# One layer of a hybrid decoder on one core: the order in which expert weights are reloaded

## The chip, the core and the metric

The kernel runs on one core of one Trainium2 chip. TensorE multiplies matrices, VectorE, ScalarE and GpSimd do the rest of the arithmetic, and SyncE issues the transfers of weights, which 16 DMA engines carry from device memory into the on-chip memory (SBUF). SyncE issues in order: a transfer that must wait for its buffer holds up every transfer behind it. The metric is the device time of one execution in microseconds (us), lower is better.

## The reference

One layer, 256 tokens, model width 1024, all in float32: an adaLN modulation, a token mixer (four differential-attention heads and eight block-sparse heads behind one input projection and one output projection), and a hierarchical mixture of experts. The last part is where the change lies:

```python
def hier_moe(h, w_group, b_group, w_expert, b_expert, w_gate, w_up, w_down):
    """h: (N, D). Top-1 group, then top-2 experts within that group."""
...
    gates = jnp.sum(jax.nn.one_hot(e_idx, N_EXPERTS, dtype=jnp.float32) * wts[..., None], axis=1)
...
    def expert(acc, prm):
        wg, wu, wd, gt = prm
        hid = jax.nn.silu(h @ wg) * (h @ wu)
        return acc + gt[:, None] * (hid @ wd), None

    out, _ = lax.scan(expert, jnp.zeros_like(h), (w_gate, w_up, w_down, gates.T))
    return out
```

There are 32 experts, each with w_gate and w_up of 1024 x 512 and w_down of 512 x 1024: 6 MB per expert, 192 MB in all, each byte of which is read once. Each token uses two experts.

## The kernel before

After the prologue (modulation, attention, output projection, router), which ends near 190 us, the kernel handles the experts in 16 **turns** (TURNS) of two experts each, the even one in the upper half of TensorE's output rows and the odd one in the lower half. For each turn it gathers up to 64 tokens (SLOTS) per expert by one-hot matmuls (L1502), multiplies them by w_gate and w_up (L1571), applies silu and the product, multiplies by w_down (L1586; L1601 in the last turn) and scatters the rows back into an accumulator that stays in PSUM (L1544).

A turn's weights come as 12 **pieces** of 1 MB, v = 0 to 11. Pieces 2u and 2u + 1 are the same sixth (u) of the even and the odd expert: 0 to 3 are w_gate, 4 to 7 w_up, 8 to 11 w_down. TensorE uses them in this order, a pair at a time. When a matmul has read a piece for the last time, it counts up unit_used for the even or the odd expert (L1575, L1590), and the piece's buffer is free.

There are 19 buffers. Every piece has a buffer among the 12 of the ring W. Seven pieces, TWO_HOMES = 0, 1, 2 and 8, 9, 10, 11, have a second one (V0 to V5 and Hn), in which pieces 8 to 11 lie in even turns (EVEN_OWN) and pieces 0, 1, 2 in odd turns (ODD_OWN). In the other turns they lie in W. So these seven can be loaded two turns ahead of the turn that last used the same buffer, while pieces 3 to 7 have one home and can be loaded only when the turn before has used them.

SyncE's program for the expert stage is first_pass (L392). It loads the 12 pieces of turn 0 and the seven two-home pieces of turn 1 as the prologue's buffers come free. Then come 173 reloads, whose order is written out by hand: load_unit (L386) waits until the piece that lies in the buffer has been used, and fetch (L367) issues the transfer (its DMA stands on L368). The reloads go in two phases. For turns 1 to 6 (RUN_AHEAD), a round takes v = 0 to 11 in the order in which the turn before uses them, two-home pieces for the turn after next, the others for the next. After the one-home pieces of turn 7, rounds 8 to 15 load all 12 pieces of one turn in the order of use.

TensorE's order within a turn n (L1622 to L1640) is: gather of n, transposes and preparation, scatter of n - 2, down projection of n - 1, then gate and up of n in four quarters (u = 0 to 3), each waiting for its two pieces (L1566). The tail behind the last gate/up is the last down projection and scatter, the final norm and the store.

Of the kernel before, what the change touches and what calls it, by code (L numbers as in the profile page):

```python
# [29 lines left out]
UPE = 6  # L30
UPT = 2 * UPE
SLOTS = 64
PASSES = SEQ // SLOTS
TURNS = N_EXPERTS // 2
LAST_TWO = TURNS // 2 - 1
ONEHOTS = 2 * TT + 1
EVEN_OWN = (8, 9, 10, 11)
ODD_OWN = (0, 1, 2)
TWO_HOMES = ODD_OWN + EVEN_OWN
RUN_AHEAD = 6  # L40


def prologue_units():
# [21 lines left out]
def slot_of(n):  # L65
    return n % RING


def uses_of(n):

    return n // RING + 1
# [21 lines left out]
def build(nc, x, c, w_ada, b_ada, pre_mix_gain, post_mix_gain, pre_ffn_gain, post_ffn_gain, w_in,  # L93
# [6 lines left out]
    with ctx:  # L100
# [3 lines left out]
        def sem(name):  # L104
            return ctx.enter_context(nc.semaphore(name))
# [105 lines left out]
        unit_used = [sem("even_used"), sem("odd_used")]  # L211
# [43 lines left out]
        def most_tokens(eng):  # L255

            eng.wait_ge(placed, 1)
            return eng.value_load(maxcnt[0:1, 0:1], min_val=0, max_val=SEQ)

        def more_passes(eng, most, one_pass, p=1):  # L260

            with eng.If(most > SLOTS * p):
                one_pass(p)
                if p + 1 < PASSES:
                    more_passes(eng, most, one_pass, p + 1)
# [25 lines left out]
        def in_own(odd, v, p):  # L291

            return p == 0 and v in (ODD_OWN if odd else EVEN_OWN)

        def home(odd, v, p):

            return V[(EVEN_OWN + ODD_OWN).index(v)] if in_own(odd, v, p) else W[slot_of(BASE + v)]

        def landing(odd, v, p):

            return own_in[v] if in_own(odd, v, p) else unit_in[slot_of(BASE + v)]
# [16 lines left out]
        def unit_source(e, u):  # L318

            if u < 4:  # L320
                w = (w_gate, w_up)[u // 2]
                v = w.rearrange("l e (h p k) f -> h (l e) p (k f)", p=P, h=2)[u % 2]
            else:
                v = w_down.rearrange("l e (h p k) f -> h (l e) p (k f)", p=P, h=2)[u - 4]
            return v[bass.ds(e, 1)].rearrange("a p f -> (a p) f")


        @block.sync
        def _(sp):
            def load(n, source):  # L330
                k = source.shape[1]
                sp.dma_start(W[slot_of(n)][:].rearrange("p (k f) -> p k f", k=k), source).then_inc(unit_in[slot_of(n)], 16)

            def wait_reader(n):

                kind, a, b = UNITS[n]
                if kind == "first":
                    sp.wait_ge(first_used, FIRST_DONE[a, b])
                    if a == 1:
                        sp.wait_ge(scale_mm, b // 2 + 1)  # L340
                elif kind == "ada":
                    sp.wait_ge(ada_used, ADA_ORDER.index(UNITS[n]) + 1)
                elif kind == "win":
                    sp.wait_ge(win_used, 2 * (a + 1))
                else:
                    sp.wait_ge(out_mm, TT)

            for n, (kind, a, b) in enumerate(UNITS):
                if n >= RING:
                    wait_reader(n - RING)  # L350
                    sp.wait_ge(unit_in[slot_of(n - IN_FLIGHT)], 16 * uses_of(n - IN_FLIGHT))
                elif n >= AHEAD:
                    sp.wait_ge(unit_in[n - AHEAD], 16)
                if kind == "first":
                    at = a * D + b // 2 * HALF
                    rows = w_ada[0].rearrange("(k p) n -> p k n", p=P)[:, 4 * (b % 2):4 * (b % 2) + 4, at:at + HALF]
                    for pair, landed in ((0, first_in[n]), (1, unit_in[n])):
                        sp.dma_start(W[n][:, 2 * pair * HALF:2 * (pair + 1) * HALF].rearrange("p (k f) -> p k f", k=2),
                                     rows[:, 2 * pair:2 * pair + 2, :]).then_inc(landed, 16)
                elif kind == "ada":  # L360
                    load(n, w_ada[0, b * P:(b + 1) * P, a * UW:(a + 1) * UW].rearrange("p (k f) -> p k f", k=1))
                elif kind == "win":
                    load(n, w_in[0].rearrange("(h k p) n -> h p k n", h=2, p=P)[b][:, :, a * 512:(a + 1) * 512])
                else:
                    load(n, w_out[0].rearrange("(h k p) n -> h p k n", h=4, p=P)[a])

            def fetch(v, odd, e, p=0):  # L367
                sp.dma_start(home(odd, v, p)[:], unit_source(e, v // 2)).then_inc(landing(odd, v, p), 16)  # L368

            def ready_at_first(v, odd):  # L370

                if not in_own(odd, v, 0):
                    wait_reader(BASE + v - RING)
                elif not odd:
                    sp.wait_ge(pt_mm, PAIRS)
                    if v > EVEN_OWN[1]:
                        sp.wait_ge(pv_mm, PAIRS)
                        sp.wait_ge(gained, 2)
                elif v == ODD_OWN[0]:
                    sp.wait_ge(gained, 2)  # L380
                elif v == ODD_OWN[1]:
                    sp.wait_ge(h_ready, 2 + TT)
                else:
                    sp.wait_ge(h3_ready, TT)

            def load_unit(turn, v):  # L386

                user = turn - (2 if v in TWO_HOMES else 1)
                sp.wait_ge(unit_used[v % 2], UPE * user + v // 2 + 1)
                fetch(v, turn % 2, 2 * turn + v % 2)  # L390

            def first_pass():  # L392
                for v in range(UPT):
                    ready_at_first(v, 0)
                    fetch(v, 0, v % 2)
                for v in EVEN_OWN + ODD_OWN:
                    ready_at_first(v, 1)
                    fetch(v, 1, 2 + v % 2)
                for turn in range(1, RUN_AHEAD + 1):
                    for v in range(UPT):  # L400
                        load_unit(turn + 1 if v in TWO_HOMES else turn, v)
                for v in range(UPT):
                    if v not in TWO_HOMES:
                        load_unit(RUN_AHEAD + 1, v)
                for turn in range(RUN_AHEAD + 2, TURNS):
                    for v in range(UPT):
                        load_unit(turn, v)

            def more_pass(p):
                first = TURNS * UPE * p  # L410
                for v in range(UPT):
                    sp.wait_ge(unit_used[v % 2], first - UPE + v // 2 + 1)
                    fetch(v, 0, v % 2, p)
                with sp.Fori(1, TURNS) as i:
                    for v in range(UPT):
                        sp.wait_ge(unit_used[v % 2], i * UPE + (first + v // 2 + 1 - UPE))
                        fetch(v, 0, i * 2 + v % 2, p)

            first_pass()
            more_passes(sp, most_tokens(sp), more_pass)  # L420
            out_v = out[0].rearrange("(t p) d -> p t d", p=P)
            for part in range(2 * TT):
                t, cols = part // 2, slice(part % 2 * 512, part % 2 * 512 + 512)
                sp.wait_ge(final_row, part + 1)
                sp.dma_start(out_v[:, t, cols], Hn[:, t, cols]).then_inc(stored, 16)
            sp.wait_ge(stored, 16 * 2 * TT)
# [1248 lines left out]
```

## Time and profile before

| | us |
|---|---|
| median of 3 runs | 649.64 |
| lowest and highest run | 649.45, 650.36 |
| profiled execution, its own time | 650.36 |
| its span | 648.6 |
| TensorE busy in it | 615.2 (95%) |
| VectorE, ScalarE, GpSimd busy | 162.8, 131.8, 66.6 |
| moved by DMA | 249.23 MB, 384 GB/s over the span |

The span runs from the first to the last instruction of the profiled execution; the device time is 1.76 us longer. The mean granted clock of TensorE is 0.988 of full speed. Both TensorE and the DMA engines are busy most of the span, so a busy share alone doesn't say which of the two sets the end. The rows that tell it are in the section after the change.

### The profile page before, as it was taken

To read this page: it belongs to the slowest core of one execution; us is meant where nothing else is said; L and a number is where in the kernel's file an instruction comes from. 1 tells how busy PE (TensorE), PEld (TensorE's weight loads), DVE (VectorE), ACT (ScalarE), POOL (GpSimd) and SP (SyncE) were. 2 spreads that over 40 slices of the span, in tenths; PEclk is the share of its full clock that TensorE was granted. 3 is DMA by queue.
4 is the path that set the end of the run, shared out by engine and by line. 5 is a ranking of instruction groups with operands and counts; after the bars stand their busy time and mean duration, and the time that the engine had idled before them with its cause. 6 is when DMAs were issued, how large, how long until landed. Compare 5 with 4: busy or idle time off the path is not lost.

```text
span 648.6 us, 8581 instructions
## 1 busy us (share of the span) xinstructions
PE 615.2 (95%) x3449; PEld 322.1 (50%) x3451; DVE 162.8 (25%) x274; ACT 131.8 (20%) x289; POOL 66.6 (10%) x154
## 2 busy tenths in 40 slices
PE   6999999999989999999999899999999999998984
PEld 5886687544573453544535354353544535344331
DVE  3734477960662100001000000100001000010104
ACT  4111234360441111111111111111111111111122
POOL 4800030022002110101101010110101101000000
PEclk9999999999969999999999999999999999999998
DMA  9999999699377999999999999999999999999991
GB/s 319 365 365 357 410 392 364 240 424 413 136 320 285 418 421 423 420 420 421 421 424 421 422 421 421 421 422 422 420 421 423 421 422 420 421 421 421 420 382 68
DMA packets 44811, 249.23 MB, mean 384 GB/s; under 512 B 5265, under 2 KB 5325, under 8 KB 18157
## 3 DMA queue, kind: packets, MB, share of 16 engines
q1 hardware_dynamic: 42304, 244.33, 92.2%
q0 software_dynamic: 1008, 3.31, 1.5%
q10 hardware_dynamic: 1470, 1.22, 0.6%
q8 instruction: 16, 0.26, 0.2%
q14 instruction: 13, 0.11, 0.0%
HBM read 247.78 MB, written 1.07 MB: 384 GB/s over the span
## 4 chain that ended last, share of the span: by engine, by line
PE 66%; DMA 21%; DVE 9%; ACT 2%; issue 1%; SPq 0%; DVEq 0%; ACTq 0%
PE PS L1571 26%; DMA W<-in_w_up_dram 19%; PE PS L1586 11%; PE PS L1502 5%; PE PS L1244 5%; DVE MOD L829 4%; PE PS L1288 3%; PE PS L1544 3%; PE PS L1405 3%; PE PS L1282 2%; PE PS L1512 2%; DMA W<-in_w_ada_dram 1%; PE PS L1601 1%; PE PS L1197 1%; DVE S L907 1%
## 5 line engine op out<-in xcount | busy, mean ns | idle before, releaser
L1571 PE MATMUL PS<-W,XT 128*64 128x512 f32 x832 | 200.1, 595 | 8.7 <-DMA W<-in_w_up_dram 8.2
L1571 PEld LDWEIGHTS PS<-W,XT 128*64 128x64 f32 x832 | 64.3, 137 | 110.5 <-issue 108.1
L1115 DVE COPY XT<-PS 128x512 f32<-128x512 f32 x16 | 11.1, 692 | 234.4 <-PE PS L1502 234.4
L1586 PE MATMUL PS<-V,HT 128*64 128x512 f32 x256 | 56.7, 595 | 0.9 <-DVE XT L1115 0.9
L1099 DVE SCALAR_TENSOR_TENSOR YL<-PS,gcol,YH 128x1024 fp32r<-128x1024 f32 x15 | 19.3, 1284 | 143.9 <-ACT YH L740 143.9
L1502 PEld LDWEIGHTS PS<-OH,H 128*128 128x128 bf16 x768 | 44.1, 114 | 12.2 <-issue 12.2
L1586 PE MATMUL PS<-W,HT 128*64 128x512 f32 x224 | 49.6, 595 | 0.0
L1502 PE MATMUL PS<-OH,H 128*128 128x128 bf16 x768 | 46.5, 221 | 0.0
L829 DVE SCALAR_TENSOR_TENSOR MOD<-W,cS,MOD 128x2048 f32<-128x2048 f32 x16 | 37.5, 2346 | 11.9 <-DMA W<-in_w_ada_dram 11.5
L740 ACT ACTIVATE YH<-PS,gcol 128x1024 fp32r<-128x1024 f32 x15 | 16.7, 1114 | 97.8 <-PE PS L1586 97.8
L1586 PEld LDWEIGHTS PS<-V,HT 128*64 128x64 f32 x256 | 18.2, 137 | 34.9 <-issue 34.9
L500 POOL COPY cur<-PG 128x4 f32 (+1 forms) x14 | 2.6, 188 | 288.9 <-PE PS L1534 288.7
L1244 PE MATMUL PS<-hT,W 128*128 128x256 f32 x128 | 30.7, 403 | 0.0
L1586 PEld LDWEIGHTS PS<-W,HT 128*64 128x64 f32 x224 | 15.5, 137 | 30.4 <-issue 30.4
L1571 PE MATMUL PS<-Hn,XT 128*64 128x512 f32 x64 | 28.8, 592 | 0.3 <-DMA W<-in_w_gate_dram 0.3
L1571 PE MATMUL PS<-V,XT 128*64 128x512 f32 x128 | 28.9, 592 | 0.0
L749 ACT COPY GU<-PS 128x512 f32<-128x512 f32 x16 | 9.4, 586 | 95.4 <-PE PS L1571 95.4
L1288 PE MATMUL PS<-hT,W 128*128 128x256 f32 x128 | 28.4, 380 | 0.0
L1244 PEld LDWEIGHTS PS<-hT,W 128*128 128x128 f32 x128 | 25.8, 204 | 4.5 <-issue 0.6
L512 POOL TENSOR_SCALAR OH<-slot_no,cur 128x64 bf16<-128x64 f32 x60 | 25.2, 444 | 25.1 <-PE PS L1534 25.1
L1288 PEld LDWEIGHTS PS<-hT,W 128*128 128x128 f32 x128 | 24.0, 190 | 3.4 <-issue 0.3
L1512 PEld LDWEIGHTS PS<-ident,GU 128*128 128x128 f32 x128 | 17.8, 208 | 14.6 <-issue 13.0
(229 smaller groups left out, 587.8 us busy)
## 6 DMA issues: line engine op xcount, KB each, us to landing
W<-in_w_up_dram SPq DMA_DIRECT2D x64, 1024.0 KB, 18.2
W<-in_w_gate_dram SPq DMA_DIRECT2D x40, 1024.0 KB, 19.2
V<-in_w_down_dram SPq DMA_DIRECT2D x32, 1024.0 KB, 18.1
W<-in_w_down_dram SPq DMA_DIRECT2D x32, 1024.0 KB, 20.4
W<-in_w_ada_dram SPq DMA_DIRECT2D x16, 1024.0 KB, 8.1
V<-in_w_gate_dram SPq DMA_DIRECT2D x16, 1024.0 KB, 22.0
W<-in_w_in_dram SPq DMA_DIRECT2D x12, 1024.0 KB, 7.7
W<-in_w_ada_dram SPq DMA_DIRECT2D x16, 512.0 KB, 5.5
```

Source lines behind the costliest of these rows:

```text
L512: nc.gpsimd.tensor_scalar(OH[:, buf, t, which * SLOTS:(which + 1) * SLOTS], slot_no[:], cur[:, buf, which, t:t + 1], None, ALU.is_equal).t ...
L740: nc.scalar.mul(YH[:], PS[:, 2:4, :].rearrange("p b f -> p (b f)"), gcol[:, buf:buf + 1]).then_inc(yh_ready, 1)
L829: nc.vector.scalar_tensor_tensor(m, W[slot_of(at)][:, :], cS[:, k:k + 1], m, ALU.mult, ALU.add).then_inc(ada_used, 1)
L1099: nc.vector.scalar_tensor_tensor(YL[:], PS[:, 2:4, :].rearrange("p b f -> p (b f)"), gcol[:, buf:buf + 1], YH[:].bitcast(f32), ALU.mult, A ...
L1244: last = nc.tensor.matmul(PS[:, projection_bank(b, s // 2), (s % 2) * SEQ:(s % 2 + 1) * SEQ], w[:, c0:c0 + P], hT[:, k, :], start=False, s ...
L1288: last = nc.tensor.matmul(PS[:, bank, s * SEQ:(s + 1) * SEQ], w[k][:, c0:c0 + P], hT[:, k, :], start=(k == 0), stop=(k == DC - 1))
L1405: last = nc.tensor.matmul(PS[:, 2 * t + half, :], qkT[:, output_chunk(k), t * P:(t + 1) * P], wo, start=(begin and k == rows[0]), stop=(en ...
L1502: last = nc.tensor.matmul(PS[:, 2 + k // 4, k % 4 * P:(k % 4 + 1) * P], H3[:, part, t, first:first + FF - 3:4], OH[:, buf, t, :], start=(t ...
L1512: last = nc.tensor.transpose(PS[:, up, k * P:(k + 1) * P], GU[:, first:first + 2 * P - 1:2], ident[:])
L1544: last = nc.tensor.matmul(PS[:, 4 + 2 * t + half, :], ST[:, buf, t * P:(t + 1) * P], y[:, half * 512:half * 512 + 512], start=False, stop= ...
L1571: last = nc.tensor.matmul(PS[rows, u // 2, :], XT[:, k, rows], home(odd, unit_of(u, which), p)[:, q * FF:(q + 1) * FF], start=(k == 0), st ...
L1586: last = nc.tensor.matmul(PS[rows, 2 + q % 2, :], HT[:, k, rows], home(odd, unit_of(u, which), p)[:, q * FF:(q + 1) * FF], start=(k == 0), ...
```

## The change

Only SyncE's order of the reloads is written anew. RUN_AHEAD and load_unit go; refill(turn, units) loads the buffers that turn - 1 has used: one-home pieces for that turn, two-home pieces for the turn after it. Each round now takes pieces 3 to 7 first, then 0, 1, 2, then 8 to 11, and this goes on to turn 13. The last rounds are: 3 to 7 of turn 14, 0, 1, 2 of turn 15, 3 to 7 of turn 15, 8 to 11 of turn 15. Each transfer waits for the same use of the same buffer as before.

```diff
-            def load_unit(turn, v):
-
-                user = turn - (2 if v in TWO_HOMES else 1)
-                sp.wait_ge(unit_used[v % 2], UPE * user + v // 2 + 1)
-                fetch(v, turn % 2, 2 * turn + v % 2)
+            def refill(turn, units):
+
+                for v in units:
+                    into = turn + 1 if v in TWO_HOMES else turn
+                    sp.wait_ge(unit_used[v % 2], UPE * (turn - 1) + v // 2 + 1)
+                    fetch(v, into % 2, 2 * into + v % 2)
...
-                for turn in range(1, RUN_AHEAD + 1):
-                    for v in range(UPT):
-                        load_unit(turn + 1 if v in TWO_HOMES else turn, v)
-                for v in range(UPT):
-                    if v not in TWO_HOMES:
-                        load_unit(RUN_AHEAD + 1, v)
-                for turn in range(RUN_AHEAD + 2, TURNS):
-                    for v in range(UPT):
-                        load_unit(turn, v)
+                last = TURNS - 1
+                one_home = [v for v in range(UPT) if v not in TWO_HOMES]
+                for turn in range(1, last - 1):
+                    refill(turn, one_home)
+                    refill(turn, TWO_HOMES)
+                refill(last - 1, one_home)
+                refill(last - 1, ODD_OWN)
+                refill(last, one_home)
+                refill(last - 1, EVEN_OWN)
```

SyncE's queue, at the first reloads, behind the last piece of the start (Hn). W4 to W11 are the ring buffers of pieces 0 to 7, V0 the second home of piece 8. Before:

```order
L368 DMA Hn<-in_w_gate_dram 128x2048 [waits h3_ready]
L368 DMA W4<-in_w_gate_dram 128x2048 [waits even_used]
L368 DMA W5<-in_w_gate_dram 128x2048 [waits odd_used]
L368 DMA W6<-in_w_gate_dram 128x2048 [waits even_used]
L368 DMA W7<-in_w_gate_dram 128x2048 [waits odd_used]
L368 DMA W8<-in_w_up_dram 128x2048 [waits even_used]
L368 DMA W9<-in_w_up_dram 128x2048 [waits odd_used]
L368 DMA W10<-in_w_up_dram 128x2048 [waits even_used]
L368 DMA W11<-in_w_up_dram 128x2048 [waits odd_used]
L368 DMA V0<-in_w_down_dram 128x2048 [waits even_used]
```

The same place now:

```order
L367 DMA Hn<-in_w_gate_dram 128x2048 [waits h3_ready]
L367 DMA W7<-in_w_gate_dram 128x2048 [waits odd_used]
L367 DMA W8<-in_w_up_dram 128x2048 [waits even_used]
L367 DMA W9<-in_w_up_dram 128x2048 [waits odd_used]
L367 DMA W10<-in_w_up_dram 128x2048 [waits even_used]
L367 DMA W11<-in_w_up_dram 128x2048 [waits odd_used]
L367 DMA W4<-in_w_gate_dram 128x2048 [waits even_used]
L367 DMA W5<-in_w_gate_dram 128x2048 [waits odd_used]
L367 DMA W6<-in_w_gate_dram 128x2048 [waits even_used]
L367 DMA V0<-in_w_down_dram 128x2048 [waits even_used]
```

W4 to W6 (pieces 0, 1, 2 of turn 2) moved behind W7 to W11 (pieces 3 to 7 of turn 1).

SyncE's queue near its end, from piece 7 of turn 14 (the first W11) to piece 7 of turn 15 (the second). V0 to V3 are pieces 8 to 11 of turn 14, V4, V5 and Hn pieces 0, 1, 2 of turn 15. Before:

```order
L368 DMA W11<-in_w_up_dram 128x2048 [waits odd_used]
L368 DMA V0<-in_w_down_dram 128x2048 [waits even_used]
L368 DMA V1<-in_w_down_dram 128x2048 [waits odd_used]
L368 DMA V2<-in_w_down_dram 128x2048 [waits even_used]
L368 DMA V3<-in_w_down_dram 128x2048 [waits odd_used]
L368 DMA V4<-in_w_gate_dram 128x2048 [waits even_used]
L368 DMA V5<-in_w_gate_dram 128x2048 [waits odd_used]
L368 DMA Hn<-in_w_gate_dram 128x2048 [waits even_used]
L368 DMA W7<-in_w_gate_dram 128x2048 [waits odd_used]
L368 DMA W8<-in_w_up_dram 128x2048 [waits even_used]
L368 DMA W9<-in_w_up_dram 128x2048 [waits odd_used]
L368 DMA W10<-in_w_up_dram 128x2048 [waits even_used]
```

And now:

```order
L367 DMA V3<-in_w_down_dram 128x2048 [waits odd_used]
L367 DMA W7<-in_w_gate_dram 128x2048 [waits odd_used]
L367 DMA W8<-in_w_up_dram 128x2048 [waits even_used]
L367 DMA W9<-in_w_up_dram 128x2048 [waits odd_used]
L367 DMA W10<-in_w_up_dram 128x2048 [waits even_used]
L367 DMA W11<-in_w_up_dram 128x2048 [waits odd_used]
L367 DMA V4<-in_w_gate_dram 128x2048 [waits even_used]
L367 DMA V5<-in_w_gate_dram 128x2048 [waits odd_used]
L367 DMA Hn<-in_w_gate_dram 128x2048 [waits even_used]
L367 DMA W7<-in_w_gate_dram 128x2048 [waits odd_used]
```

V0 to V3 moved from behind the first W11 to ahead of it; eleven transfers stood between the two W11 before, seven stand there now.

## Rows read from the trace of the kernel before

**Rows 1.** The page, part 2: the span in 40 equal slices.

```profile
DMA  9999999699377999999999999999999999999991
GB/s 319 365 365 357 410 392 364 240 424 413 136 320 285 418 421 423 420 420 421 421 424 421 422 421 421 421 422 422 420 421 423 421 422 420 421 421 421 420 382 68
```

**Rows 2.** Chain that ended last, turns 7 to 8: start us, us, what.

```profile
398.58 3.58 PE PS L1571 x16
402.16 2.80 PE PS L1502 x48
...
407.67 7.02 PE PS L1586 x32
414.69 10.30 PE PS L1571 x48
424.99 0.68 PE PS L1512 x4
425.66 3.58 PE PS L1571 x16
```

**Rows 3.** The same chain: turns 5 to 6, and the end.

```profile
345.57 25.70 DMA W<-in_w_up_dram
...
566.92 25.66 DMA W<-in_w_up_dram
...
592.72 3.63 PE PS L1571 x15
...
596.74 25.71 DMA W<-in_w_up_dram
...
622.59 3.67 PE PS L1571 x16
...
629.58 7.07 PE PS L1601 x32
```

**Rows 4.** TensorE's waits: line waited for, us in total, times, longest.

```profile
PE PS L1571 <- DMA W<-in_w_up_dram: 8.2, 9, 1.4
```

**Rows 5.** SyncE in order of time, first reloads: start us, us, what, count.

```profile
198.43 1.25 SPq L368 DMA_DIRECT2D W<-in_w_gate_dram  x2
...
201.86 0.80 SPq L368 DMA_DIRECT2D W<-in_w_gate_dram  x2
...
205.29 0.81 SPq L368 DMA_DIRECT2D W<-in_w_up_dram  x2
...
209.80 0.80 SPq L368 DMA_DIRECT2D W<-in_w_up_dram  x2
...
217.86 1.43 SPq L368 DMA_DIRECT2D V<-in_w_down_dram  x2
...
228.53 0.43 SPq L368 DMA_DIRECT2D W<-in_w_gate_dram  x1
```

**Rows 6.** Stretches: length, busy by engine, granted clock, DMA share, GB/s.

```profile
187.00:188.00 1.00, 0.16 (x1) 0.00 (x0) 0.87 (x5) 0.51 (x2) 0.00 (x0) 0.50 1.02 426
191.00:198.40 7.40, 7.40 (x69) 4.94 (x70) 3.13 (x14) 0.59 (x1) 0.00 (x0) 0.89 0.02 6
198.40:199.00 0.60, 0.60 (x5) 0.14 (x2) 0.52 (x3) 0.00 (x0) 0.00 (x0) 1.00 0.00 0
199.00:201.00 2.00, 2.00 (x12) 0.72 (x10) 0.23 (x1) 0.00 (x0) 1.49 (x5) 1.00 0.76 213
201.00:210.00 9.00, 9.00 (x53) 3.39 (x50) 0.00 (x0) 1.86 (x6) 2.68 (x9) 1.00 1.01 426
240.00:300.00 60.00, 60.00 (x365) 26.84 (x365) 5.15 (x6) 8.67 (x19) 5.70 (x17) 1.00 1.01 420
590.00:605.00 15.00, 14.37 (x112) 8.19 (x110) 1.28 (x2) 2.36 (x6) 0.00 (x0) 1.00 1.01 418
```

More of the change, by code:

```diff
@@ L39 @@
 TWO_HOMES = ODD_OWN + EVEN_OWN
-RUN_AHEAD = 6
 def prologue_units():
```

## The prediction

> **What bounds the kernel now.** I read the page's throughput row first [rows 1]. From the fourteenth slice on, which is the whole expert stage, the DMA engines are fully busy at 418 to 424 GB/s until the last two slices. The weights are one stream that never pauses, so two questions decide the time: when does the stream start, and what is left to do behind the piece that TensorE waits for last?
>
> I call a piece v(t): piece v (0 to 11) of turn t (0 to 15). Turn 0 is loaded at the start, and so are the seven two-home pieces of turn 1. The other 192 - 19 = 173 pieces are reloads, numbered in the order in which SyncE issues them. In the kernel before, 7(5) is reload 56, 7(6) is 68, 7(7) is 77, 7(14) is 157 and 7(15) is 169.
>
> TensorE's turn comes next [rows 2]. With no wait in it, the last quarter of gate/up (u = 3, which reads pieces 6 and 7) starts at 398.58 and again at 425.66: a turn is 27.08 us of TensorE. The end of the chain of waits gives the stream [rows 3]: 7(6) lands at 345.57 + 25.70 = 371.27, 7(15) at 596.74 + 25.71 = 622.45. Those are 101 reloads in 251.18 us, 2.487 us each. Twelve take 29.84 us, so a turn of the stream is 2.76 us longer than one of TensorE. That is why 7(14) lands at 566.92 + 25.66 = 592.58 and 7(15) 29.87 us later, with TensorE waiting for each. Its waits are short, 8.2 us in nine pieces, none above 1.4 us [rows 4]. But the arrival of 7(15) sets the end: the u = 3 work that it releases starts at 622.59, the last down projection at 629.58, and everything behind is a fixed tail. The four down pieces 8 to 11(15) come after 7(15), the last about 622.45 + 9.95 = 632.4, when the first half of that projection has covered it.
>
> **Part 1: the head of the stream.** Before the first reload the DMA engines stand still: 6 GB/s from 191.0 to 198.4 [rows 6]. The kernel before issues 0(2) and 1(2) at 198.43, as soon as TensorE has used pieces 0 and 1 of turn 0; 2(2) and 3(1) at 201.86; 4(1) and 5(1) at 205.29; 6(1) and 7(1) at 209.80 [rows 5]. The change puts 0, 1 and 2 of turn 2 behind 7(1). The first reload is now 3(1), which waits for a piece used 201.86 - 198.43 = 3.43 us later. SyncE is in order, so nothing can pass it. That is 3.43 us of idle stream.
>
> Only this one piece is then in the queue until 205.29. The piece itself takes 2.49 us, and a queue that starts from empty is slow: 213 GB/s over the first 2 us instead of about 426, so about 1.0 us is lost in starting [rows 6]. The first bytes show 0.57 us or more behind the issue. 3(1) would then be done near 202.2 + 0.57 + 2.49 + 1.0 = 206.2, and 4(1), issued at 205.29, would show its first bytes near 205.9. The second start is nearly covered; its lower bound is 0 and its upper bound another full start, 1.0, plus the 0.6 until its first bytes. I take 0.6, nearer the lower end, since the two overlap. Head: +4.0 us (3.4 to 5.0).
>
> The Trainium skill (DMA: Bandwidth & Descriptors, Latency and other measured facts) puts a first byte at about 600 ns and a fixed cost of about 2 us on a DMA. The first figure agrees with the 0.57 us; if the fixed cost were paid whole at a second start from empty, the head would come near 5.4, an estimate from that page. The sum does not use it.
>
> Does the queue run dry again? With 4(1) flowing from 205.9, reloads 2 to 8 (4 to 7(1), then 0, 1, 2(2), all issued from 205.29 to about 212) keep it busy for 7 x 2.49 = 17.4 us, to 223.3 or later. The next, 8(2), is issued at 217.86 in either kernel [rows 5], as its release is the down projection of turn 0. That is 5.4 us of margin, where the kernel before had 8 pieces from 199 plus 1.0, to 219.9, and only 2.0. Reload 13, 3(2), now waits for a use at about 228.5 [rows 5], and four down pieces more have carried the queue to 233.3. Each later turn adds 2.76 us of margin. So the 4.0 us stays one shift of the whole stream. The stream is full from there to its end, 420 GB/s in 240 to 300 [rows 6], so nothing catches the shift up.
>
> **Part 2: the order at the end.** The kernel before leaves its run-ahead at turn 7 and loads each turn in the order of use. The changed kernel keeps the run-ahead until the end: 8 to 11(14) are loaded before 7(14), not behind it. 7(14) becomes reload 12 x 13 + 5 = 161 instead of 157, and lands 4 x 2.487 = 9.95 us later: 602.5, or 606.5 with the head. Could TensorE be later than that by itself? No: from 398.58 (turn 7), seven turns with no wait bring its u = 3 to 588.1. So it waits for 7(14), as now.
>
> Behind 7(14) come 0, 1, 2(15) and 3 to 7(15): 8 pieces, so 7(15) lands only 19.9 us after 7(14), at 626.4. But after 7(14) TensorE must still do u = 3 of turn 14, the gather of turn 15, a scatter, the down projection of turn 14 and three quarters of gate/up [rows 2]: 27.08 us. It starts u = 3 of turn 15 no earlier than 606.5 + 0.1 + 27.1 = 633.7. The step between the last two u = 3 falls from 29.87 to 27.08, which gives back 2.79. Order: +9.95 - 2.79 = +7.16 us.
>
> The down pieces 8 to 11(15) land by 606.5 + 12 x 2.487 = 636.3, and the last down projection starts 6.99 us behind u = 3, at 640.8. The tail waits for nothing new and has its old length.
>
> In steady state the changed order costs TensorE the same wait per turn (2.76) wherever it is bound by 7(t), now from about turn 6 on. The two waits at turns 5 and 6 move, and that is worth nothing, as the stream sets the end. The issue queue of SyncE changes only its order; the other four engines have the same instructions.
>
> **Sum.** 4.0 + 7.2 = +11.2 us. On the profiled execution: span 648.6 + 11.2 = 659.8, and with the 1.76 around the span 661.5. The median of the runs shown is 0.72 below the profiled run: 649.64 + 11.2 = 660.8 us.
>
> **Rivals.**
> Only one of the two terms holds, 15 in 100. If the order at the end were harmless (TensorE able to follow the 8 pieces as they land), the time is the shift alone, 649.6 + 4.0 = 653.6; the unbroken turn of 27.08 speaks against it. If the head delay were absorbed, it is 649.6 + 7.2 = 656.8; the flat 421 GB/s speaks against that.
>
> The queue runs dry again, or TensorE's clock falls, 7 in 100. A clock that falls in waits would make the last u = 3 group take twice its 3.6 us, giving 664 to 665. The granted clock was 0.50, its 1.2 GHz level, in 187 to 188, where TensorE had stood nearly still [rows 6]. In 590 to 605, with waits of the kind that the change brings more of, it is 1.00, the 2.4 GHz level [rows 6]. The Trainium skill (TensorE: Matmul & The Clock Gate, HAM oscillation) warns that matmul bursts between DMA waits fall to the low clock; it speaks against this change, and by that rule the time would be this rival's. A further dry spell at turn 1 costs what it lasts, 1 to 3 us.
>
> Faster, 3 in 100. The changed order loads 3 to 7(t), which are needed soon, ahead of 0, 1, 2(t+1), which are not. If TensorE were the bound and its waits for weights were the cost, they would vanish: 649.6 - 8.2 = 641.4 [rows 4]. It decides only if the stream had slack, that is, if 8 to 11(14) could pass ahead of 7(14) within idle DMA time. Rows 1 show none after slice 14.
>
> No change, 2 in 100: the stream has hidden slack at both ends and the two orders are equal, 649.6.
>
> **How the numbers follow.** Forecast 660.8 with chance 0.73; its own range, from the head's bounds (3.4 to 5.0) and half a microsecond for the last piece's timing, is 659.7 to 662.3. To hold 8 in 10 with the nearest part of the rivals I take 657.5 to 663.5. A measurement of this kernel can tell 0.2% (1.3 us) from no change. Slower by more than that: 0.73 + 0.15 + 0.07 = 0.95; faster 0.03; within 0.2% 0.02.
>
> **What would show it.** In the changed profile the first reload is issued near 202 instead of 198.43, and the DMA is nearly idle until 202.6. The last wait of the chain for in_w_up ends near 606.5, for 7(14), and the final 27 us before u = 3 of turn 15 are all TensorE, with no DMA piece in the chain. The last u = 3 starts near 633.7, the last down projection near 640.8. Total bytes and the 421 GB/s stay. The stream ends 4 us later than before, near 635, well ahead of TensorE's last work. I am wrong in part 1 if the stream's end does not move, in part 2 if the last wait for in_w_up is still that of 7(15).

## The result and the profile after

| | before | after |
|---|---|---|
| median, lowest to highest run (us) | 649.55, 649.03 to 650.36 | 661.56, 660.84 to 661.91 |
| profiled execution: time, span | 650.36, 648.6 | 663.14, 661.3 |
| TensorE's waits for in_w_up | 8.2 in 9 | 17.0 in 17 |
| moved by DMA | 249.23 MB | 249.23 MB |

The changed kernel is slower by 12.0 us: ratio 1.0182, interval 1.0165 to 1.020. The forecast was 660.8. The profiled execution of the changed kernel, 663.14, isn't among its four runs in the table; that of the kernel before, 650.36, is.

The slices of the page, in the order of [rows 1]:

```profile
DMA  8999999698556999999999999999999999999941
GB/s 309 370 364 353 409 389 368 246 423 346 206 240 254 421 421 421 421 421 422 422 422 422 421 422 421 422 422 421 421 421 424 420 422 422 421 419 421 422 194 67
```

The stream is as flat as before, at 419 to 424 GB/s, but it stops earlier before the end: the last slice but one shows 194 where it was 382. So TensorE is working alone longer. The stream's own end moved from about 631 to about 636. In stretches as in [rows 6], before and after:

```profile
628.00:631.00 3.00, 3.00 (x15) 1.57 (x15) 0.53 (x1) 0.43 (x2) 0.00 (x0) 1.00 0.90 374
631.00:634.00 3.00, 3.00 (x18) 1.01 (x14) 0.00 (x0) 0.00 (x0) 0.00 (x0) 1.00 0.08 33
```

```profile
633.00:636.00 3.00, 3.00 (x16) 1.18 (x14) 0.00 (x0) 0.60 (x1) 0.00 (x0) 1.00 0.89 366
636.00:639.00 3.00, 2.46 (x12) 0.58 (x8) 0.00 (x0) 0.41 (x1) 0.00 (x0) 1.00 0.09 33
```

The end of the chain of waits says how much (start us, us, what), against [rows 3]:

```profile
551.67 0.33 SPq L367
...
552.04 25.68 DMA W<-in_w_up_dram
...
577.86 3.63 PE PS L1571 x15
...
581.88 25.70 DMA W<-in_w_up_dram
...
607.72 3.65 PE PS L1571 x16
611.37 2.81 PE PS L1502 x48
...
616.89 7.02 PE PS L1586 x32
623.90 10.30 PE PS L1571 x48
634.20 0.68 PE PS L1512 x4
634.88 3.63 PE PS L1571 x16
...
641.83 7.07 PE PS L1601 x32
```

The last transfer in the chain is that of 7(14), which lands at 581.88 + 25.70 = 607.58. In the kernel before it was that of 7(15). Between the last two u = 3 (607.72 and 634.88) the chain holds 27.16 us of TensorE and no transfer. The last down projection starts 6.95 us behind, where it was 6.99.

The first reload, in SyncE's order of time, against [rows 5], and the stretches, against [rows 6]:

```profile
202.27 0.33 SPq L367 DMA_DIRECT2D W<-in_w_gate_dram  x1
```

```profile
203.00:205.00 2.00, 2.00 (x12) 0.61 (x10) 0.00 (x0) 0.00 (x0) 0.00 (x0) 1.00 0.89 250
...
206.00:208.00 2.00, 2.00 (x19) 1.09 (x20) 0.00 (x0) 1.18 (x4) 1.06 (x4) 1.00 0.70 217
...
225.00:232.00 7.00, 7.00 (x35) 2.60 (x31) 0.00 (x0) 0.59 (x1) 0.00 (x0) 1.00 1.02 426
232.00:240.00 8.00, 8.00 (x82) 5.30 (x82) 0.92 (x2) 1.78 (x3) 0.00 (x0) 1.00 1.01 420
...
605.00:620.00 15.00, 14.36 (x112) 8.17 (x110) 1.29 (x2) 2.36 (x6) 0.00 (x0) 1.00 1.01 418
```

There are two slow starts, at 203 and again at 206, and then no dry spell (a stretch in which the queue of transfers is empty). The clock stays at 1.00 through the waits. TensorE's list of waits has, where [rows 4] had 8.2 in nine:

```profile
PE PS L1571 <- DMA W<-in_w_up_dram: 17.0, 17, 1.4
```

**A measure free of the prologue.** The prologue varies by a microsecond or more between executions. I compare profiles by the **distance**, the time from the start of the first gate/up matmul of turn 0 to the start of the last u = 3. It is 622.59 - 194.75 = 427.84 before, and 634.88 - 195.12 = 439.76 after: +11.92. The starts are in these rows of TensorE in order of time, before and after:

```profile
194.75 10.52 PE L1571 MATMUL PS<-W,XT 128*64 128x512 f32 x48
```

```profile
195.12 10.52 PE L1571 MATMUL PS<-W,XT 128*64 128x512 f32 x48
```

### The profile page after: what moved, and what is told of

It reads as the page before. It is cut to its first block, busy times and chain, and to the rows that moved or that the text cites. A ratio compares the mean times of both kernels' runs of the same rounds, so it can differ in the third digit from the quotient of the medians.

```text
span 661.3 us, 8583 instructions
## 1 busy us (share of the span) xinstructions
PE 617.8 (93%) x3451; PEld 322.5 (49%) x3451; DVE 163.0 (25%) x274; ACT 131.9 (20%) x289; POOL 66.5 (10%) x154
## 2 busy tenths in 40 slices
DMA packets 44812, 249.23 MB, mean 377 GB/s; under 512 B 5266, under 2 KB 5326, under 8 KB 18158
## 3 DMA queue, kind: packets, MB, share of 16 engines
HBM read 247.78 MB, written 1.07 MB: 376 GB/s over the span
## 4 chain that ended last, share of the span: by engine, by line
PE 51%; DMA 36%; DVE 9%; ACT 2%; issue 1%; SPq 1%; DVEq 0%; ACTq 0%
DMA W<-in_w_up_dram 35%; PE PS L1571 20%; PE PS L1586 6%; PE PS L1244 5%; DVE MOD L829 3%; PE PS L1288 3%; PE PS L1502 3%; PE PS L1405 3%; PE PS L1282 2%; PE PS L1544 2%; DMA W<-in_w_ada_dram 2%; PE PS L1512 1%; PE PS L1601 1%; PE PS L1197 1%; DVE S L907 1%
```

## The experiments

The executions of these runs scatter more (the kernel before gives 646.3 to 652.6 us in 24 runs of the first set), so a step of 1 us is read from the distance above, and the ratio to the kernel before, run beside it, stands next to it. "Expected" is the change of the distance. Each distance comes from one profile, and it holds one thing that has nothing to do with the order: how fast the first pieces of the stream get going. With SyncE's order the same up to there, 200 to 210 moves 354 GB/s in ahead_11 and 413 in the kernel before (below, and in the last section), which is worth up to about 1 us. So a step below 1 us is read only where a row beside it shows the same.

| kernel | distance | against before | expected | median us | ratio, interval |
|---|---|---|---|---|---|
| head_only | 432.21 | +4.37 | +4.4 | 654.98 | 1.0085, 1.0055 to 1.0115 |
| head_pair | 431.28 | +3.44 | +3.4 | 653.53 | 1.0050, 1.0029 to 1.0072 |
| end_only | 437.36 | +9.52 | +7.2 | 659.10 | 1.0143, 1.0111 to 1.0174 |
| end_clean | 435.12 | +7.28 | +7.2 | 657.58 | 1.0107, 1.0079 to 1.0135 |
| middle_only | 430.01 | +2.17 | 0 | 651.04 | 1.0020, 1.0001 to 1.0039 |
| middle_late | 427.87 | +0.03 | 0 | 650.09 | 0.9995, 0.9976 to 1.0015 |
| ahead_13 | 439.84 | +12.00 | +11.9 | 661.32 | 1.0194, 1.0153 to 1.0235 |
| ahead_11 | 435.24 | +7.40 | +6.3 | 657.86 | 1.0120, 1.0078 to 1.0161 |
| ahead_9 | 430.03 | +2.19 | +0.8 | 650.06 | 0.9999, 0.9977 to 1.0021 |
| halves | 428.47 | +0.63 | -1.7 | 651.14 | 1.0006, 0.9988 to 1.0023 |
| quarters | 428.87 | +1.03 | -2.6 | 652.17 | 1.0013, 0.9994 to 1.0032 |
| halves_both | 427.92 | +0.08 | -1.2 | 649.59 | 0.9988, 0.9971 to 1.0005 |

**The head alone.** head_only changes round 1 of the kernel before; head_pair puts two pieces in front.

```diff
                 for turn in range(1, RUN_AHEAD + 1):
-                    for v in range(UPT):
+                    for v in ((3, 4, 5, 6, 7, 0, 1, 2, 8, 9, 10, 11) if turn == 1 else range(UPT)):
```

> The kernel before with one edit: the round of turn 1 takes pieces 3 to 7 ahead of 0, 1, 2. Theory (one stream of 173 reloads sets the end): the stream starts one pair of pieces later (3.43 us) and starts a second time from empty behind the lone piece 3, about 1.0 us by the profile of the changed kernel (434 GB moved at 205 and 229 GB/s in 206 to 208). So +4.4 us, 654.0, and the last wait for in_w_up still ends at 7(15). Rival (TensorE's waits for weights, whose sum rose from 8.2 to 17.0 us, are the loss and come from the later rounds): no change here, 649.6.

(The "434 GB" in it is a slip: 0.43 MB moved in those 2 us.)

```diff
+                    for v in ((2, 3, 4, 5, 6, 7, 0, 1, 8, 9, 10, 11) if turn == 1 else range(UPT)):
```

> As head_only, but the round of turn 1 begins with a pair: 2, 3, 4, 5, 6, 7, 0, 1, then 8 to 11. Theory: the start is just as late (3.43 us), but two pieces keep the queue fed past 205.3, when the next pair is released, so there is no second start: +3.4 us, 653.0, 1.0 us below head_only. Rival for the second start (the extra beyond 3.43 is something else, such as the order itself): same time as head_only.

The chain of head_only ends as that of the kernel before, with 7(15) (601.41 + 25.70 = 627.11):

```profile
597.38 3.63 PE PS L1571 x15
...
601.41 25.70 DMA W<-in_w_up_dram
...
627.24 3.68 PE PS L1571 x16
```

The late start costs 3.44 us, all of it at the end of the kernel 420 us later. The lone piece costs another 0.93. The rival that the waits of the later rounds are the loss is out: it gave head_only nothing.

Where the 0.93 comes from can be read from the changed kernel: the issue and the time to landing of 3(1), the lone piece, and of 4(1) behind it.

```profile
L367 SPq DMA_DIRECT2D W<-in_w_gate_dram x1: 328/328/328, 202.3 to 202.3; - x1
DMA to landing us min/median/max: 4.7/4.7/4.7
```

```profile
L367 SPq DMA_DIRECT2D W<-in_w_up_dram x1: 328/328/328, 205.7 to 205.7; - x1
DMA to landing us min/median/max: 4.7/4.7/4.7
```

Each lands 4.7 us behind its issue, so the two landings are as far apart as the two issues, 205.66 - 202.27 = 3.39 us, where a fed queue lands a piece every 2.49. That is 0.90 us lost. Of the 4.7 us, 2.2 are on top of the piece's own 2.49; for 4(1), 1.3 of them run beside the end of 3(1), which lands at 206.97. The Trainium skill (DMA: Bandwidth & Descriptors, Latency and other measured facts) speaks of a fixed cost of about 2 us for a DMA, with which the 2.2 agree.

**The end alone.** end_only takes the changed kernel and puts round 1 back in the old order.

```diff
-                for turn in range(1, last - 1):
+                refill(1, range(UPT))
+                for turn in range(2, last - 1):
```

> The changed kernel with the round of turn 1 back in the order 0 to 11, all later rounds as changed. Theory: the head cost is gone, the cost of the order at the end stays: four pieces more ahead of 7(14), 9.95 us, less 2.79 us of shorter last step = +7.2 us, 656.8. The chain's last wait for in_w_up ends near 602.5 for 7(14), then 27.1 us of TensorE alone. Rival (sum of TensorE's waits is the loss): +8.8 us less what the head gave.

It missed by 2.3 us. The stretches of end_only show a part of that:

```profile
232.00:233.00 1.00, 1.00 (x8) 0.38 (x8) 0.00 (x0) 0.60 (x1) 0.00 (x0) 1.00 1.20 352
233.00:234.00 1.00, 1.00 (x8) 0.39 (x6) 0.00 (x0) 0.00 (x0) 0.00 (x0) 1.00 0.72 303
238.00:239.00 1.00, 1.00 (x17) 0.99 (x15) 0.45 (x1) 0.00 (x0) 0.00 (x0) 1.00 0.71 180
239.00:240.00 1.00, 1.00 (x13) 0.88 (x11) 0.84 (x2) 0.00 (x0) 0.38 (x2) 1.00 0.84 336
```

The stream has two gaps in round 2, and in 232 to 240 it moves 358 GB/s where the kernel before moves 424: 1.25 us of stream. With the stream started early, the eight pieces of round 1 and the four down pieces are through near 230 to 232, and behind them there is now only 3(2), then the pair 4, 5(2), then 6, 7(2), released by TensorE 3.4 and 4.3 us after the one before. That gives the first gap: 3(2) is 2.49 us of stream, and the next issue is 3.4 us away. It doesn't give the second: the pair 4, 5(2), issued from 231.43, is 4.97 us of stream, and 6(2) was issued at 235.73, 4.3 us behind it, so transfers were waiting in 238 to 240. Why the stream is slow there stays open. In the changed kernel itself the late head covers the first gap, and the second isn't there either: its stretches from 225 to 240 are at 426 and 420. One cost hid the other, so the parts of a change undone one at a time need not add up to the whole.

The gaps are not the whole miss. 11(2), the last piece issued ahead of them, lands 11.5 us behind its issue (221.5) in end_only and 10.0 behind it in the kernel before. So about 1.5 us of the 2.3 were there before the first gap, from a slow start (389 GB/s in 200 to 210 against 413), and 0.8 are left for the gaps.

middle_only, run beside it, shows such gaps too: the changed order in rounds 2 to 6 alone.

> The kernel before with rounds 2 to 6 in the changed order (3 to 7, then 0, 1, 2, then 8 to 11), round 1 and everything from turn 7 on as before. Theory: the stream starts and ends as before, so no change, 649.6 within 0.3, though TensorE's waits at turns 5 and 6 (0.8 and 2.7 us) vanish. They come back later as waits or idle, since 7(15) lands when it did. Rival (waits are the loss): 3.5 us faster, 646.1.

It should have been free and took 2.17 us. Here 11(2) lands 10.4 us behind its issue, so 0.3 to 0.4 were there before the gaps, and up to 1.8 are the gaps' (398 GB/s in 225 to 232 and 352 in 232 to 240). That both kernels come out near 2.2 us is in part luck: the shares differ. Two more runs separate the gaps from the order: end_clean also puts round 2 back, middle_late changes only rounds 3 to 6.

```diff
+                refill(1, range(UPT))
+                refill(2, range(UPT))
+                for turn in range(3, last - 1):
```

> The changed kernel with the rounds of turns 1 and 2 back in the order 0 to 11. In end_only, where only round 1 was put back, the stream ran dry twice in round 2: 352 and 303 GB/s in 232 to 234, 180 and 336 in 238 to 240, as 3(2) was issued at 228.04 with only down pieces left in the queue. Theory: with round 2 in the old order the queue has its margin back and no dry spell is left; the cost of the order at the end stands alone. From the first gate/up matmul to the last u = 3: before 427.84, end_only 437.36, here 427.84 + 7.2 = 435.0; no slice of the stream below 415 GB/s between 216 and 620. Rival (the extra 2.3 us of end_only belongs to the order at the end, which is then worth 9.5): 437.4.

> The kernel before with rounds 3 to 6 in the changed order. Theory: 427.84 from the first gate/up matmul to the last u = 3 (within 0.3), as before, without TensorE's waits at turns 5 and 6; middle_only, which also changed round 2, took 430.01 through two dry spells at 231 to 233 and 237 to 239. Rival (any change of the order in the middle costs 2 us): 430.0.

Both came out within 0.1 us. middle_late shows that this other order costs nothing in the middle while the queue stays fed and the count of pieces at the end is the same. TensorE's waits at turns 5 and 6 are gone from it, as expected, and came back later: its sum is the old one.

```profile
PE PS L1571 <- DMA W<-in_w_up_dram: 8.0, 8, 1.4
```

Here is the end of the chain of end_clean:

```profile
572.74 3.63 PE PS L1573 x15
...
576.76 25.69 DMA W<-in_w_up_dram
...
602.59 3.65 PE PS L1573 x16
...
618.79 10.30 PE PS L1573 x48
...
629.76 3.63 PE PS L1573 x16
```

Its u = 3 of turn 14 stands 602.59 - 194.64 = 407.95 behind the first matmul, before it was 592.72 - 194.75 = 397.97: +9.98 for four pieces. The last step is 27.17 instead of 29.87.

**How far ahead to run.** Here only the number RUN_AHEAD of the kernel before changes, to 13, 11 and 9.

> The kernel before with RUN_AHEAD 13 in place of 6: its first-phase order (0, 1, 2, then 3 to 7, then 8 to 11) is kept to round 13, then 3 to 7 of turn 14 and all of turn 15. Theory (count of pieces ahead): 7(13) is reload 12 x 12 + 8 = 152, lands at 622.45 - 17 x 2.487 = 580.2; from there TensorE needs two whole turns of 27.08, as 7(14), reload 161, lands at 602.5 before it is wanted: last u = 3 at 634.3 instead of 622.5, +11.9 us, 661.5. That is as slow as the changed kernel although the stream starts early. Rival (only the four down pieces ahead of 7(14) cost, as in the prediction's sum): +7.2.

> RUN_AHEAD 11. Theory: 7(11) is reload 128, lands at 520.5, then four turns of TensorE without a wait (27.08 each): last u = 3 at 628.8, +6.3 us, 655.9. Each round less of run-ahead gives back the 2.77 us by which a turn of the stream is longer than one of TensorE. Rival (a fixed cost of the switch or none at all): +11.9 as for 13, or 0.

> RUN_AHEAD 9. Theory: 7(9) is reload 104, lands at 460.8, then six turns of TensorE without a wait: 623.3, +0.8 us, 650.4; here stream and TensorE end almost together. With 8 it would be 0. Rival: 649.6, or a cost that does not fall with the rounds.

ahead_13 has nothing of the changed head and is as slow as the changed kernel. In it 7(13) is seven pieces later than in the kernel before (reload 152 against 145), and two turns of TensorE without a wait follow. The three u = 3 in its chain:

```profile
577.79 3.65 PE PS L1571 x16
...
604.98 3.58 PE PS L1571 x16
...
632.07 3.63 PE PS L1571 x16
```

They are 27.19 and 27.09 us apart: the piece that comes late sets everything behind it. The rival, +7.2 from the pieces ahead of 7(14) alone, is out. ahead_11 has four such turns (521.97 to 630.42, 27.11 each). Its u = 3 of turn 11 came about 1 us later than counted, which is the 1.1 that it misses by, and the reason lies in the first 10 us of the stream. The first row is of the kernel before, the second of ahead_11, the third of ahead_9:

```profile
200.00:210.00 10.00, 10.00 (x59) 3.77 (x56) 0.00 (x0) 1.86 (x6) 3.68 (x11) 1.00 0.98 413
```

```profile
200.00:210.00 10.00, 10.00 (x56) 3.62 (x52) 0.00 (x0) 1.76 (x5) 3.99 (x13) 1.00 0.93 354
```

```profile
200.00:210.00 10.00, 10.00 (x60) 3.78 (x57) 0.00 (x0) 1.91 (x6) 3.62 (x11) 1.00 0.97 377
```

SyncE's order is the same there. ahead_11 moved 0.59 MB less in that stretch, 1.4 us of stream, of which 0.43 is its later prologue. ahead_9 is 0.86 us short; the other 0.5 of its miss stays open. Its profile is also its slowest of ten executions, and by the medians it equals the kernel before. So the step from 9 to 13 rounds is shown; whether 9 costs 0.8 or nothing isn't.

**An earlier start.** If a late start costs its full length, an early one should pay. halves splits the first two reloads and issues the first halves two matmul pairs earlier; quarters does so in four steps.

```diff
+                width = UW // 2
+                for part in range(2):
+                    cols = slice(part * width, (part + 1) * width)
+                    for v in (0, 1):
+                        if part < 2 - 1:
+                            sp.wait_ge(part_used, 2 * (part + 1))
+                            landed = part_in
+                        else:
+                            sp.wait_ge(unit_used[v], 1)
+                            landed = landing(0, v, 0)
+                        sp.dma_start(home(0, v, 0)[:, cols], unit_source(4 + v, 0)[:, cols]).then_inc(landed, 16)
...
+                                elif late and u == 0 and q % 2 == 1:
+                                    last.then_inc(part_used, 1)
```

> The kernel before, its first two reloads, 0(2) and 1(2), each split into two transfers of half a piece; the first halves are issued when TensorE has used the first half of pieces 0 and 1 of turn 0, two matmul pairs (1.7 us) earlier than now. Theory (a us of stream at the head is a us of the whole kernel): the stream starts near 196.7 instead of 198.4 and everything to 7(15) moves with it: 1.7 us faster, 647.9, for a stream that still sets the end. Rival (the idle head costs only when it grows, as TensorE itself ends the kernel otherwise): 649.6.

> As halves, with four transfers of a quarter piece each, the first issued after one matmul pair, near 195.8. Theory: 2.6 us faster, 647.0, if quarter pieces (2 KB per partition) flow as fast as halves and the first quarters are not a start of their own; a dry spell between quarters would put it back to the 1.7 of halves. By its own work TensorE reaches the last u = 3 at 619.8, 2.7 us before 7(15) lands, so more than 2.7 us can't be had. Rival: 649.6.

Neither was faster. In halves the first transfer is issued at 196.63, as meant, and by 210 the stream is ahead: 368 GB/s in 197 to 210 where the kernel before has 329, which is 1.2 us of stream. But it stops when it meets the next release, that of the down pieces:

```profile
218.00:219.00 1.00, 1.00 (x8) 0.49 (x6) 0.00 (x0) 0.00 (x0) 0.00 (x0) 1.00 1.01 287
219.00:220.00 1.00, 1.00 (x7) 0.35 (x5) 0.00 (x0) 0.00 (x0) 0.00 (x0) 1.00 0.69 188
```

The prediction had put the kernel's margin there at 2.0 us; a start 1.7 us earlier leaves 0.3, less than the 0.57 until first bytes, so this was to be seen beforehand. The stretch 217 to 225 moves 345 GB/s against 418, 1.4 us of stream, and the gain is spent.

quarters moved 309 GB/s in 197 to 210, with a prologue 0.85 us later. Where its 1.03 us come from stays open. The limit of 2.7 us in its expectation is wrong too: 619.8 is turn 14's late u = 3 (592.72) and one turn more. Counted from turn 7 without a wait, TensorE would reach the last u = 3 at 398.58 + 8 x 27.08 = 615.2.

halves_both splits 8(2) and 9(2) as well (the same edit for v = 8 and 9, behind the first halves' use in the down projection of turn 0).

> As halves, with 8(2) and 9(2) split into halves too, each first half issued when the down projection of turn 0 has used the first halves of its buffers, near 216.1 instead of 217.9. In halves the stream started 1.7 us earlier and ran dry at 218 to 220 (287 and 188 GB/s), waiting for that release. Theory: with it closed the gain at the head is kept, less about 0.5 us that a start on half pieces loses (404 instead of 426 GB/s in 201 to 210): 1.2 us faster than before, 426.6 from the first gate/up matmul to the last u = 3. Rival (splitting costs what it gives, in whatever place): 427.8 to 428.5 as in halves.

The spell at 218 is closed (414 GB/s in 217 to 225), and still the gain is not there. This time the stream is slow in its first microseconds:

```profile
199.00:200.00 1.00, 1.00 (x8) 0.32 (x6) 0.44 (x2) 0.00 (x0) 0.26 (x2) 1.00 0.76 270
200.00:201.00 1.00, 1.00 (x6) 0.29 (x4) 0.00 (x0) 0.00 (x0) 1.00 (x4) 1.00 0.84 254
201.00:202.00 1.00, 1.00 (x8) 0.39 (x6) 0.00 (x0) 0.00 (x0) 0.94 (x3) 1.00 1.07 328
202.00:203.00 1.00, 1.00 (x8) 0.33 (x6) 0.00 (x0) 0.59 (x1) 0.00 (x0) 1.00 0.98 295
203.00:204.00 1.00, 1.00 (x6) 0.29 (x4) 0.00 (x0) 0.00 (x0) 0.00 (x0) 1.00 0.96 299
```

From 197 to 210 halves_both moves 330 GB/s on average and the kernel before, with its later start, 329: what the early start gave, the slow stretch took. It isn't the half pieces as such: halves, with the same transfers there, moved 320, 393, 279, 365 and 434 GB/s in these five slices. So halves kept a gain as far as 217 and lost it to a gap, and halves_both had none to keep. That an earlier start would pay to the end is thus argued, not shown. No version here beats the kernel before.

## Point by point: where the prediction held and where it missed

**What bounds the kernel.** The stream at one rate, counted in reloads of 2.487 us, placed each landing. The position of 7(14) moved by 9.98 us for four reloads (end_clean), the whole by 12.00 for ahead_13 where the count gives 11.9. TensorE's waits follow from the stream: in middle_late those at turns 5 and 6 are gone, later ones have come in their place (8.0 us in eight against 8.2 in nine), and the time is the same.

**Part 1, the head: +4.0 forecast, +4.37 measured** by head_only. The late release was 3.43 forecast and 3.44 measured. The second start was the term mis-sized: 0.6 taken, 0.93 measured by head_only against head_pair. It was also worked out by the wrong sum. The prediction let the end of 3(1) cover most of the start of 4(1) and chose between 0 and 1.6. The landings give it straight: both pieces land 4.7 us behind their issues, so the loss is the step between two releases less one piece of stream, 3.43 - 2.49 = 0.94, and the prediction had both numbers. In the profile after, 206 to 208 moves 217 GB/s instead of 426, which is 0.98 us of stream.

**The margins behind the head** held in the changed kernel: of the stretches read from 208 to 605, none is below 406 GB/s (210 to 217). But the sentence that nothing would run dry holds only because the head is late. With 3.4 us less of it (end_only, middle_only) there are gaps in round 2. The prediction worked the margin of 3(2) out for the late queue only; the same sum with the early one (work to 229.8, issue at 228.04 and 0.57 until its first bytes) leaves 1.2 us, and the 2.49 of 3(2) carry the queue to 232.3, just when the first bytes of 4(2), issued at 231.43, arrive. That is an estimate for the first gap alone.

**Part 2, the order at the end: +7.2 forecast, +7.28 measured** by end_clean. Both of its halves are seen: +9.98 at u = 3 of turn 14 and 27.17 instead of 29.87 in the last step.

**The sum.** 4.37 + 7.28 = 11.65 of the 11.92 in the profiles. The remaining 0.27 lies within what two starts of the same order differ by (0.9 us in ahead_9, 1.0 in ahead_11). Against the median, 660.8 was forecast and 661.56 measured. For the profiled execution 661.5 was forecast and 663.14 measured: 0.7 of that is the distance (11.2 forecast), 0.4 the later prologue (195.12 against 194.75), and 0.4 what follows the last u = 3 (26.4 us against 26.0), which the forecast took as unchanged. The forecast end of the stream, near 635, contradicts its own 636.3 for the last down pieces; 11(15), issued at 613.6, lands 23.8 us later, at 637.4.

**The rivals.** One term alone (653.6 or 656.8) is what head_only (654.98) and end_clean (657.58) give; the change has both. The clock did not fall: it is 1.00 in 605 to 620, where the last of the seventeen waits ends, none of which is above 1.4 us, and the last u = 3 takes 3.63 us where it took 3.67. The Trainium skill (TensorE: Matmul & The Clock Gate, HAM oscillation) tells of a kernel whose DMA waits were longer than the bursts of matmuls between them. Here a wait of 1.4 us at most stands in a turn of 27, so the prediction was wrong to say that by that rule the clock would fall. Further gaps in the stream exist, but in the kernels with an early head. Faster and unchanged fall with the ratio.

## What to carry to other kernels

Where one stream of transfers is the bound, count pieces: what matters is when the queue first gets work, and how many pieces land ahead of the last one that the compute engine needs with much work behind it. Loading far ahead is worth nothing at the end, as it puts pieces that are needed late in front of those that are needed soon; go back to the order of use early enough for the stream's surplus per turn (2.76 us here) to make up for it. And when a part of a change is undone to price it, look whether the stream still runs full: here a late start hid gaps that cost about 0.8 us in end_only and up to 1.8 in middle_only. And where a single piece stands alone in the queue, the loss is the step between two releases less the piece's own time in the stream (3.43 - 2.49 here).

## What the runs showed of the hardware that was not expected

The first microseconds of the same stream differ between executions: 354, 377, 413 and 427 GB/s in 200 to 210 for four kernels with the same order there (ahead_11, ahead_9, before, ahead_13; for the last, whose prologue ended 2.5 us earlier, part of it is the earlier start). The first piece of 1 MB lands 4.7 us behind its issue in the kernel before and 7.0 in ahead_11 and ahead_9. This difference stays in the time to the end: the distances of ahead_9 and ahead_11 are 1.4 and 1.1 us above the count. Why the start differs isn't settled.

The stream can also be slow with transfers waiting: end_only moved 180 GB/s in 238 to 239 with 6(2) and 7(2) issued more than 1.5 us before. No run tells why.

Transfers of half a piece (4 KB per partition) moved 254 to 328 GB/s in 199 to 204 in halves_both, while the DMA engines showed 0.76 to 1.07 of their time busy, and 279 to 434 in the same slices of halves. Whole pieces in the kernel before reached 426 GB/s 2 us after the first bytes. With such a spread between two executions, no run here says what half a piece costs.
